# Sharing the sample-attention key products between GpSimd and VectorE

**Profile.** How to read it: one execution, slowest core, us unless ns; L and a number is a source line. 1 busy time by engine, 2 the same in 40 slices (tenths; PEclk the granted TensorE clock), 3 DMA queues, 4 the chain that set the end, 5 groups by cost and what they waited for, 6 DMA issues and landing times.

```text
span 1580.4 us, 32294 instructions
## 1 busy us (share of the span) xinstructions
PE 1536.9 (97%) x12484; PEld 1497.0 (95%) x12484; DVE 1053.1 (67%) x1640; ACT 804.5 (51%) x1297; POOL 105.9 (7%) x137
## 2 busy tenths in 40 slices
PE   7999999999999999999999799999999999999998
PEld 6999999999998899999989589999999999999998
DVE  5578756666566577775579757665567786576654
ACT  5566535444443456564345555444465754454442
POOL 1000011000220010000220010000210001200000
PEclk9999999999999999999999799999999999999999
DMA  5444455555555348886669625555554445555552
GB/s 194 160 161 137 161 186 187 178 176 174 185 178 182 118 148 275 292 273 207 233 236 319 229 93 180 176 177 180 185 195 161 136 161 171 176 187 186 179 173 102
DMA packets 268086, 292.67 MB, mean 185 GB/s; under 512 B 6068, under 2 KB 260404, under 8 KB 267982
## 3 DMA queue, kind: packets, MB, share of 16 engines
q1 hardware_dynamic: 264860, 283.32, 53.9%
q0 software_dynamic: 2544, 7.83, 1.4%
q10 hardware_dynamic: 578, 0.08, 0.0%
HBM read 282.99 MB, written 8.22 MB: 184 GB/s over the span
## 4 chain that ended last, share of the span: by engine, by line
PE 88%; DVE 5%; ACT 3%; issue 2%; DMA 1%; SPq 0%; DVEq 0%; ACTq 0%
PE banks L502 27%; PE banks L504 26%; PE banks L506 26%; DVE wlo L476 2%; ACT whi L468 2%; PE banks L969 1%; PE banks L1453 1%; PE banks L960 1%; DVE prod L2134 1%; DMA raw<-in_w_in_c 1%; PE banks L2238 0%; PE banks L2275 0%; DMA raw<-in_w_in_a 0%; PE banks L523 0%; PE banks L2217 0%
## 5 line engine op out<-in xcount | busy, mean ns | idle before, releaser
L468 ACT ACTIVATE whi<-raw 128x1024 fp32r<-128x1024 f32 (+1 forms) x480 | 500.9, 1045 | 619.9 <-PE banks L506 538.9
L476 DVE TENSOR_TENSOR wlo<-raw,whi 128x1024 fp32r<-128x1024 f32 (+1 forms) x480 | 581.3, 1213 | 330.3 <-ACT whi L468 329.6
L502 PE MATMUL banks<-xh,whi 128*128 128x264 f32 x2560 | 741.7, 290 | 5.8 <-DVE xl L624 5.0
L504 PE MATMUL banks<-xl,whi 128*128 128x264 f32 x2560 | 727.3, 284 | 0.0
L506 PE MATMUL banks<-xh,wlo 128*128 128x264 f32 x2560 | 726.8, 284 | 0.0
L502 PEld LDWEIGHTS banks<-xh,whi 128*128 128x128 f32 x2560 | 484.3, 189 | 9.9 <-DVE xl L624 5.9
L504 PEld LDWEIGHTS banks<-xl,whi 128*128 128x128 f32 x2560 | 484.8, 189 | 0.8 <-issue 0.5
L506 PEld LDWEIGHTS banks<-xh,wlo 128*128 128x128 f32 x2560 | 481.9, 188 | 0.0
L502 PE MATMUL banks<-acth,whi 128*128 128x264 f32 x1216 | 345.6, 284 | 1.5 <-DVE actl L1711 1.5
L504 PE MATMUL banks<-actl,whi 128*128 128x264 f32 x1216 | 344.8, 284 | 0.0
L506 PE MATMUL banks<-acth,wlo 128*128 128x264 f32 x1216 | 344.3, 283 | 0.0
(11 more groups left out here) (328 smaller groups left out, 1051.5 us busy)
## 6 DMA issues: line engine op xcount, KB each, us to landing
raw<-in_w_up SPq DMA_DIRECT2D x88, 1024.0 KB, 4.9
raw<-in_w_in_a SPq DMA_DIRECT2D x48, 1024.0 KB, 5.1
raw<-in_w_down SPq DMA_DIRECT2D x32, 1024.0 KB, 5.0
raw<-in_w_out_a SPq DMA_DIRECT2D x24, 1024.0 KB, 5.0
raw<-in_w_down SPq DMA_DIRECT2D x16, 768.0 KB, 4.3
raw<-in_w_in_b SPq DMA_DIRECT2D x12, 1024.0 KB, 5.2
raw<-in_w_in_c SPq DMA_DIRECT2D x12, 1024.0 KB, 5.7
states<-in_state_gla SPq DMA_DIRECT2D x8, 512.0 KB, 6.5
```

The costliest lines, as they stand in the source:

```text
L468: act.activation(whi[:, slot, 0:k, side], raw[:, slot, 0:k, side], ACT.Copy)\
L476: dve.tensor_tensor(wlo[:, slot, 0:k, side], raw[:, slot, 0:k, side], whi[:, slot, 0:k, side].bitcast(F32), ALU.subtract)\
L502: pe.matmul(bank[:, 0:TOK], whi[:, slot, c, side], rh[:, c0 + c, :], start=(c0 + c == 0), stop=False)
L504: pe.matmul(bank[:, 0:TOK], whi[:, slot, c, side], rl[:, c0 + c, :], start=False, stop=False)
```

**Starting point.**

| what | value |
|---|---|
| median of three runs | 1587.96 us |
| profiled execution, its own time | 1582.16 us |
| its span | 1580.4 us |
| TensorE busy, share of span | 97% |
| VectorE busy | 67% |
| ScalarE busy | 51% |
| GpSimd busy | 7% |
| from 860 to 870 us: TensorE, VectorE, ScalarE, GpSimd busy | 10.00, 9.90, 6.70, 0.00 us |
| from 880 to 890 us: the same | 4.01, 7.36, 3.58, 0.52 us |
| granted clock of TensorE from 860 to 870, from 880 to 890 us | 1.00, 0.59 |

**Task.**

```
D_MODEL, SEQ, DEC_BATCH, PAGE_SIZE, MOBA_HEADS, MOBA_DH = 1024, 256, 8, 128, 16, 64
qkv = rmsnorm(x) @ w_in_c                        # prompt and samples
past_k = cache_k[page_table]                     # 8 samples x 2 pages x 128 x 1024
logits[b, h, s] = sum_d q[b, h, d] * past_k[b, s, h, d] * scale + bias
out = softmax(logits) @ past_v                   # then @ w_out_c
```

**Patch.** GpSimd multiplies the even pages (0, 2, ..., 14) and VectorE the odd ones; VectorE still makes all sums. Half 0 of prod now belongs to the even pages, half 1 to the odd ones, each with its own counter, and a product waits until all sums of the samples before it are made. On GpSimd four even pages stand ahead of the store of k and four ahead of the store of v. In step 9 + 2b VectorE multiplies page 2b + 1 and sums it; in the step after that (for the last sample in the same step, 23) it sums page 2b.

```diff
--- before.py
+++ after.py
@@ -1932,7 +1932,8 @@
                            + ([f"pv{k - 3}"] if 3 <= k < 7 else [])
                            + ([f"o{k - 2}"] if k >= 2 else [])
                            + (["spt", "pnt"] if k == 2 else []))])
-        keys_multiplied = sem("keys_multiplied")
+        odd_multiplied = sem("odd_multiplied")
+        even_multiplied = sem("even_multiplied")
         keys_summed = sem("keys_summed")
         SB, ACC, MISC, TB, OB = allps[:, 0:2, :], allps[:, 2:4, :], ps[4], allps[:, 5:7, :], ps[7][:, 0:SEQ]
         BLOCKS = ((0, SEQ), (SEQ, SEQ + P))
@@ -1984,10 +1985,14 @@
             shifted = bass.AP(tensor=scratch.ap().tensor, offset=0,
                               ap=[[1, P], [STRIP + 1, MH], [1, 2 * P]])
             pool.dma_start(strip[:, :, :], shifted).then_inc(strip_landed, 16)
+            for b in range(4):
+                even_page(pool, b)
             pool.wait_ge(unturned, 2 * (IN2["turn"] + DC))
             pool.dma_start(A["k_new_prompt"][0, 0].rearrange("(b p) h d -> p b (h d)", p=P),
                            vt[:, :, D:2 * D]).then_inc(k_stored, 16)
             store(pool, A["k_new_sample"][0].rearrange("b o h d -> (b o) (h d)"), vts[:, D:2 * D])
+            for b in range(4, NSAMP):
+                even_page(pool, b)
             pool.wait_ge(unturned, 2 * (IN2["turn"] + 2 * DC))
             store(pool, A["v_new_prompt"][0, 0].rearrange("(b p) h d -> p b (h d)", p=P),
                   vt[:, :, 2 * D:3 * D])
@@ -2006,14 +2011,14 @@
                     load_page(sp, n)
             if piece >= 8:
                 for n in (2 * piece - 8, 2 * piece - 7):
-                    sp.wait_ge(keys_multiplied, n - PAGE_SLOTS + 1)
+                    page_multiplied(sp, n - PAGE_SLOTS)
                     load_page(sp, n)
 
         def sp_pages(sp, first, last):
 
             for n in range(first, last):
                 if n < NPG + PAGE_SLOTS:
-                    sp.wait_ge(keys_multiplied, n - PAGE_SLOTS + 1)
+                    page_multiplied(sp, n - PAGE_SLOTS)
                 elif n == NPG + PAGE_SLOTS:
                     sp.wait_ge(mm_done, 2 * IN2["piece"] + 3 * DC)
                 elif n == NPG + PAGE_SLOTS + 1:
@@ -2030,10 +2035,9 @@
 
         SPREAD_AT = {DC + 1: 0, **{DC + 2 * b: b for b in range(1, NSAMP)}}
 
-        def keys_at(i):
-
-            last = 3 * DC - 1
-            return range(i - KEYS_FROM, NPG if i == last else i - KEYS_FROM + 1) if i >= KEYS_FROM else ()
+        def page_multiplied(eng, n):
+
+            eng.wait_ge(odd_multiplied if n % 2 else even_multiplied, n // 2 + 1)
 
         def pe_heads(pe, new_norm):
 
@@ -2123,18 +2127,35 @@
                         dve.wait_ge(q_hi, e + 1)
                         dve.tensor_tensor(q_parts[LO_ROW:LO_ROW + NSAMP, side], QB[0:NSAMP, e, :],
                                           q_parts[0:NSAMP, side].bitcast(F32), ALU.subtract).then_inc(q_lo, 1)
-                for n in keys_at(i):
-                    key_scores(dve, n)
-
-        def key_scores(dve, n):
-
-            b = n // NPAGES
+                b = (i - KEYS_FROM) // 2
+                if i >= KEYS_FROM and (i - KEYS_FROM) % 2 == 0:
+                    odd_page(dve, b)
+                    key_sums(dve, 2 * b + 1)
+                if i > KEYS_FROM and (i - KEYS_FROM) % 2 == 1 or i == 3 * DC - 1:
+                    key_sums(dve, 2 * b)
+
+        def odd_page(dve, b):
+
+            n = 2 * b + 1
             dve.wait_ge(keys_landed[n % PAGE_SLOTS], 16 * (n // PAGE_SLOTS + 1))
             dve.wait_ge(q_ready, b + 1)
-            dve.tensor_tensor(prod[:, n % 2, :], page_slot(n), q_row[:, b % 2, :], ALU.mult)\
-                .then_inc(keys_multiplied, 1)
-            dve.wait_ge(keys_multiplied, n + 1)
-            dve.tensor_reduce(sc[:, n % NPAGES, b * MH:(b + 1) * MH], prod[:, n % 2, :]
+            need(dve, keys_summed, 2 * b)
+            dve.tensor_tensor(prod[:, 1, :], page_slot(n), q_row[:, b % 2, :], ALU.mult)\
+                .then_inc(odd_multiplied, 1)
+
+        def even_page(pool, b):
+
+            n = 2 * b
+            pool.wait_ge(keys_landed[n % PAGE_SLOTS], 16 * (n // PAGE_SLOTS + 1))
+            pool.wait_ge(q_ready, b + 1)
+            need(pool, keys_summed, 2 * b)
+            pool.tensor_tensor(prod[:, 0, :], page_slot(n), q_row[:, b % 2, :], ALU.mult)\
+                .then_inc(even_multiplied, 1)
+
+        def key_sums(dve, n):
+
+            page_multiplied(dve, n)
+            dve.tensor_reduce(sc[:, n % NPAGES, n // NPAGES * MH:(n // NPAGES + 1) * MH], prod[:, n % 2, :]
                               .rearrange("p (h d) -> p h d", h=MH), AX.X, ALU.add)\
                 .then_inc(keys_summed, 1)
 
@@ -2188,7 +2209,8 @@
                 if i in SPREAD_AT:
                     b = SPREAD_AT[i]
                     act.wait_ge(q_spread, b + 1)
-                    need(act, keys_multiplied, NPAGES * (b - 1))
+                    need(act, odd_multiplied, b - 1)
+                    need(act, even_multiplied, b - 1)
                     act.activation(q_row[:, b % 2, :], QB.rearrange("p e d -> p (e d)"), ACT.Copy)\
                         .then_inc(q_ready, 1)
                 if i > DC:
```

**Effect.** About level: a run takes 0.45% more time than it did.

The kernel became slower: 1591.53 us, the median of eight runs (1589.89 to 1594.67), against 1583.67 us for the kernel before, the median of eight too (1582.05 to 1589.5). The ratio is 1.0045 with a 95% interval of 1.0033 to 1.0056, that is 5.2 to 8.9 us more, under half a percent but clear of noise.

What follows compares the result with a forecast made beforehand. The prediction took TensorE to bound the projection and VectorE's tail to bound the first logits. One product of about 1.2 us leaves the tail: 1588.0 - 1.2 = 1586.8 us, range 1583 to 1591.

Steps and rivals of the forecast that it cites:

- VectorE's remaining operations keep their length while GpSimd works: Tail from 877.20 to 883.20 us: steps counted at their old lengths, less one product, about 1.2 us.
- The sum: Whole kernel: 1588.0 - 1.2 = 1586.8 us, a change below 0.1%.
- VectorE is not behind, so only the tail counts, and the other seven products give nothing.: Second and third thirds of the projection: TensorE full, VectorE waiting for ScalarE's rounding; seven products save nothing, the tail's about 1.2 us.
- the 4.3 that were forecast: TensorE's idle gap before the logits: shrinks from 5.5 to about 4.3 us.
- GpSimd keeps up.: GpSimd's last product: can start at about 875.9, is needed at about 880.8, leaving 4.9 us; should be just in time.
- the lower of the two estimates: GpSimd product of 1024 elements, scaled by width: 2.4 us from 628 ns, the other 4.6 us from 1182 ns.
- The strongest way to slower is a GpSimd product of 9 us.: Shared memory slows GpSimd's products; VectorE's subtractions stall for seven pages, about 1608 us; slower as a whole 0.13.
- The attention behind it: Attention stage after the projection: starts with TensorE at half clock as before.

**Why the prediction was wrong.**

The prediction was 1586.8 us (range 1583 to 1591) and no measurable change; the kernel took 1591.53 us, 5.2 to 8.9 us more than before.

**The step that failed: VectorE's remaining operations keep their length while GpSimd works.** The sum took one 1.2 us product out of the tail behind the last weight tile and left every other VectorE operation at 1.22 us. In the trace after the change all eight GpSimd products meet a VectorE product or subtraction and hold it up: five products take 3.36 to 3.43 us and three subtractions 3.38 us, instead of 1.22. That adds 17.4 us (17.04 + 10.14 less eight times 1.22) where 9.8 us were taken away. This exclusion is the main cause. With seven of GpSimd's eight products cut to one head of 16 and so from 2.38 to 0.32 us, all waits and hand-overs kept, VectorE's operations beside them are back at 1.2 to 1.3 us and the kernel takes 1585.49 us against 1585.32 (ratio 1.0004, 0.9991 to 1.0018). With GpSimd's work in full but begun beside VectorE's sum, it takes 1586.63 us (ratio 1.0005, 0.9994 to 1.0016), against 1.0045 (1.0033 to 1.0056) for the change.

It is an exclusion and not a sharing of speed: a VectorE subtraction begun 0.09 us behind a GpSimd product ended 1.09 us after it, and GpSimd, begun during a subtraction, ended 2.25 us after that. It was seen for VectorE operations with two sources in SBUF, the on-chip memory of the buffers. Sums, with one source, stayed at 1.20 to 1.22 us beside GpSimd's products where these were made to start with them. The Trainium skill has this rule (SBUF — State Buffer, "SBUF: two separate sides"): VectorE and GpSimd share a pair of ports under an exclusive lock, and with a VectorE operation that has two inputs in SBUF against a GpSimd operation that reads it, whichever comes second "fully blocks". The traces agree, with the 1.09 us and 2.25 us that the blocked side needed once it was let in.

**"VectorE is not behind, so only the tail counts, and the other seven products give nothing."** Before the change this was true at the last weight tile (0.03 us between ScalarE's rounding and VectorE's subtraction), but barely: seven tiles earlier VectorE was 1.23 us late, and it had only just caught up. The change undid it. VectorE now needs 2 x 1.14 for subtractions, 1.25 for its product, 2 x 1.14 for sums and about 2.2 of standing still in two steps, 8.0 us (870.71 to 878.70), against 7.3 for two of TensorE's tiles (by ScalarE's roundings before the change, at 861.52, 868.82 and 876.11 us). It gets 3.83 us behind, and its tail, from the last subtraction to the first logits, is 6.8 us instead of 5.9, not 4.7. Both make TensorE's wait for the first logits 10.1 us instead of 5.5. TensorE also waits twice for VectorE in the middle of the projection, 1.7 us in all, so the other seven pages did not stay under its work. The tail of 4.7 us did appear in the kernel with the narrow GpSimd products (882.21 to 886.87 us), and TensorE's wait there was 4.20 us, near the 4.3 that were forecast.

**"GpSimd keeps up."** Right. A product of 1024 elements takes 2.38 us alone, the lower of the two estimates, and VectorE never waited for one in the change's own trace. The question of whether GpSimd is fast enough hid the question of what it does to its neighbour. The Trainium skill gives 4497 ns for a tensor_tensor add of 2048 elements (GPSIMD Engine Reference, "3.1 Elementwise — side-by-side cycle accounting"), half of which, 2.25 us, is an estimate near the measured 2.38.

**"The strongest way to slower is a GpSimd product of 9 us."** The cause was named, both engines using one memory, but it was laid on GpSimd as a loss of speed, at a price that no row showed. GpSimd's products took 2.38 to 3.22 us; the loss fell on VectorE, as a block of 2.2 us each.

**The order of the products** was not priced at all. With all products back on VectorE in the new order, ScalarE waits 6.7 us in all for weight loads, which follow page reloads that are let go later, and the stretch up to the output projection is 1.3 us longer than before. The time (ratio 1.0011, 0.9997 to 1.0025) neither confirms nor excludes a cost of that size. With the narrow GpSimd products, in the same order, ScalarE has no such wait and the stretch is 1.8 us shorter than before. So the order can't be the main cause; what it adds in the change itself stays open.

**The attention behind it gives 1.6 us back.** TensorE runs at 1.2 GHz for 10.2 us behind the first logits, not 15.8, as the clock falls and returns 4.8 us later (886.7 and 903.7 against 881.9 and 898.9 us) while the logits come 10.35 us later: more of the slow stretch lies under TensorE's idle wait. The prediction let this part stand as before. That the clock is the reason is argued from the traces: with 10.2, 14.2, 14.4, 15.8 and 17.2 us of slow clock behind the first logits the attention took 43.1, 44.2, 44.2, 44.7 and 45.3 us, the 14.2, 14.4 and 17.2 being the kernels with narrow GpSimd products, with all products on VectorE and with GpSimd copies. The kernel whose GpSimd products begin beside the sums is off this line, with a second slow stretch from 903.6 to 907.0 us and 46.0 us of attention.

**What to carry to other kernels.**

Before work moves from VectorE to GpSimd, list which VectorE operations will run beside it. In these traces those with two SBUF sources stand still for as long as GpSimd's operation lasts, so a 1.2 us product that takes GpSimd 2.4 us costs a busy VectorE about 2.2 us to save 1.2. The cost shrinks if GpSimd's operations fall on idle time or on one-source work, and where they start can be chosen: one wait that began them beside a sum took back most of the loss (ratio 1.0005 instead of 1.0045). No kernel here was measurably faster than the one before.

**What the runs showed of the hardware.**

- The profile shows a blocked operation as a long one, not as idle time: VectorE is busy 9.96 of 10 us from 840 to 850 us while it stands still for part of it. Minimum and maximum of a group (1209/2286/3417 ns) give it away; the mean (1226 ns for all subtractions) hardly does.
- A GpSimd copy with one source (1.10 us) blocked VectorE's two-source product in the one place where they met: the product took 2.06 us and ended 1.07 us after the copy. A copy of 1024 elements takes 1.04 us against 2.38 us for the product.
- The clock's return to 2.4 GHz did not follow the first logits at a fixed distance: 15.8 us before, 10.2 us after the change.
